# Hybrid decoder step: the tables for the sample states are built for two pairs of heads at a time, in two sets of buffers

### What is the reference?

```python
def wkv_scan(S0, r, w, k, v, kk, a):
    def step(S, inp):
        r_t, w_t, k_t, v_t, kk_t, a_t = inp
        sa = jnp.einsum('bhij,bhj->bhi', S, -kk_t)
        S = S * w_t[:, :, None, :] + sa[..., None] * (kk_t * a_t)[:, :, None, :] + v_t[..., None] * k_t[:, :, None, :]
        return S, jnp.einsum('bhij,bhj->bhi', S, r_t)
    xs = tuple(jnp.moveaxis(t.astype(F32), 1, 0) for t in (r, w, k, v, kk, a))
    S, ys = lax.scan(step, S0.astype(F32), xs)
    return S, jnp.moveaxis(ys, 0, 1)
```

### What was edited?

The tables are now written by `x_tables(p, k)` for both heads of a pair, those of V with k = 0 and those of U with k = 1. Even pairs use `khat`, odd pairs `vT`, a buffer of the same size whose earlier contents are no longer read (`x_buf`). The V tables of the first two pairs stand ahead of VectorE's wait for the read-out products (`ro_ps`), their U tables behind the output addition of the samples. From there VectorE adds and scales a pair (`sample_state`) and, after the first two of these, builds the four tables of the pair two further on. TensorE waits once for each pair, and issues even head and odd head with k = 0, then both with k = 1. The operations and their shapes and numbers are the same.

```diff
--- before.py
+++ after.py
@@ -269,6 +269,7 @@
         sq_half = part_max
         g2b, nfb = view(small0 + 9728, 2, D), view(small0 + 9728 + 2048, D)
         rho, khat, vT = PM[:, 0:NPAIR], PM[:, NPAIR:2 * NPAIR], PM[:, 2 * NPAIR:3 * NPAIR]
+        x_buf = (khat, vT)
         modD = scratch("modD", (NB + 1, 6 * D))
 
 
@@ -1403,6 +1404,19 @@
                     if m == 2 and i < NTP:
                         masked_pairs(i + 1, range(0, 2))
 
+            own = same[0:NSM, 3, 0:NSM:NS].unsqueeze(2).broadcast_to([NSM, NB, HD])
+
+            def x_tables(p, k):
+                for e in range(2):
+                    x = x_buf[p % 2][0:NSM, 2 * e + k, 0:512].rearrange("s (b i) -> s b i", b=NB)
+                    src = Ub[0:NSM, 2 * p + e] if k else TM[0][p][0:NSM, 0, 64 * e:64 * e + 64]
+                    ins = dve.tensor_tensor(x, src.unsqueeze(1).broadcast_to([NSM, NB, HD]), own, ALU.mult)
+                    if k:
+                        ins.then_inc(x_ready, 1)
+
+            dve.wait_ge(tm_out, 4 * NTT)
+            x_tables(0, 0)
+            x_tables(1, 0)
             dve.wait_ge(ro_ps, 2 + 1)
             dve.wait_ge(ro_out, 2 + 1)
             done(dve.tensor_tensor(Rb[0:NSM], Rb[0:NSM], psum[0:NSM, 5, :].rearrange("s (h i) -> s h i", h=H), ALU.add), r_out_s)
@@ -1410,23 +1424,21 @@
             dve.wait_ge(ro_out, 2)
             done(dve.tensor_tensor(YT[:, :, NP_:], psum[:, 6, 0:256].rearrange("p (a t) -> p a t", a=NPAIR),
                               ro_sb[:, 1].rearrange("p (a t) -> p a t", a=NPAIR), ALU.add), y_out)
-            own = same[0:NSM, 3, 0:NSM:NS].unsqueeze(2).broadcast_to([NSM, NB, HD])
+            def sample_state(p):
+                dve.wait_ge(x_ps, 2 * p + 2)
+                st = rho[:, p, 0:512]
+                then(dve.tensor_tensor(st, st, psum[:, p % 2, :], ALU.add))
+                st3 = st.rearrange("p (b i) -> p b i", b=NB)
+                done(dve.tensor_tensor(st3, st3, CC[:, p, NP_ + NS - 1:NT:NS].unsqueeze(2).broadcast_to([128, NB, HD]), ALU.mult), x_out)
+
             dve.wait_ge(u_out, NTP + 1)
-            for h in range(H):
-                if h >= 2:
-                    dve.wait_ge(x_ps, h - 1)
-                xv, xu = khat[0:NSM, 2 * (h % 2), 0:512], khat[0:NSM, 2 * (h % 2) + 1, 0:512]
-                dve.tensor_tensor(xv.rearrange("s (b i) -> s b i", b=NB),
-                                  TM[0][h // 2][0:NSM, 0, 64 * (h % 2):64 * (h % 2) + 64].unsqueeze(1).broadcast_to([NSM, NB, HD]), own, ALU.mult)
-                done(dve.tensor_tensor(xu.rearrange("s (b i) -> s b i", b=NB),
-                                       Ub[0:NSM, h].unsqueeze(1).broadcast_to([NSM, NB, HD]), own, ALU.mult), x_ready)
-                if h % 2 == 1:
-                    p = h // 2
-                    dve.wait_ge(x_ps, h + 1)
-                    st = rho[:, p, 0:512]
-                    then(dve.tensor_tensor(st, st, psum[:, p % 2, :], ALU.add))
-                    st3 = st.rearrange("p (b i) -> p b i", b=NB)
-                    done(dve.tensor_tensor(st3, st3, CC[:, p, NP_ + NS - 1:NT:NS].unsqueeze(2).broadcast_to([128, NB, HD]), ALU.mult), x_out)
+            x_tables(0, 1)
+            x_tables(1, 1)
+            for p in range(NPAIR):
+                sample_state(p)
+                if p < 2:
+                    x_tables(p + 2, 0)
+                    x_tables(p + 2, 1)
 
 
             for p in range(NPAIR):
@@ -2135,14 +2147,16 @@
                 pe.matmul(dst, TM[0][p][0:N, 0, sl], AT[0][0:N, h, 384:384 + N], start=True, stop=False)
                 ins = pe.matmul(dst, Ub[0:N, h, :], AT[0][0:N, h, 128:128 + N], start=False, stop=True)
             ins.then_inc(y_ps, 1)
-            for h in range(H):
-                p, sl = h // 2, slice(64 * (h % 2), 64 * (h % 2) + 64)
-                pe.wait_ge(x_ready, h + 1)
-                if h >= 4:
+            for p in range(NPAIR):
+                pe.wait_ge(x_ready, 2 * p + 2)
+                if p >= 2:
                     pe.wait_ge(x_out, p - 1)
-                xv, xu = khat[0:N, 2 * (h % 2), 0:512], khat[0:N, 2 * (h % 2) + 1, 0:512]
-                pe.matmul(psum[sl, p % 2, :], TM[0][p][0:N, 1, sl], xv, start=True, stop=False)
-                pe.matmul(psum[sl, p % 2, :], TM[0][p][0:N, 2, sl], xu, start=False, stop=True).then_inc(x_ps, 1)
+                for k in range(2):
+                    for e, sl in enumerate((slice(0, 64), slice(64, 128))):
+                        ins = pe.matmul(psum[sl, p % 2, :], TM[0][p][0:N, 1 + k, sl], x_buf[p % 2][0:N, 2 * e + k, 0:512],
+                                        start=(k == 0), stop=(k == 1))
+                        if k == 1:
+                            ins.then_inc(x_ps, 1)
 
             pe.wait_ge(y_out, NTP + 1)
             pe.wait_ge(s_out, NTP)
```

### Where does the old version spend its time?

One profiled execution on the slowest core, in us unless ns is written; L12 is line 12 of the kernel. 1 busy time (PEld: TensorE's weight loads), 2 busy tenths in 40 slices (PEclk: granted clock), 3 DMA queues, 4 the chain that ended last, 5 costly groups with the idle time before them and its releaser, 6 DMA issues.

```text
span 2028.3 us, 32968 instructions
## 1 busy us (share of the span) xinstructions
PE 1807.5 (89%) x12181; PEld 1200.2 (59%) x12181; DVE 646.3 (32%) x1279; ACT 403.4 (20%) x950; POOL 329.7 (16%) x545
## 2 busy tenths in 40 slices
PE   3899988699997699999799999889999999999967
PEld 0577732288883365555476754667666666666632
DVE  2421017534414655444000023841111111111147
ACT  1111014211112233444100001211111111111121
POOL 4000000054300200333000000002222222222210
PEclk9899997689976799999899999999999999999988
DMA  9112025300010505998802040239999999999976
GB/s 299 51 63 94 17 86 201 127 2 2 3 22 17 216 26 175 333 331 292 305 1 83 1 157 10 70 116 400 393 376 383 386 374 392 391 385 380 383 250 245
DMA packets 125607, 397.48 MB, mean 196 GB/s; under 512 B 29746, under 2 KB 31796, under 8 KB 103865
## 3 DMA queue, kind: packets, MB, share of 16 engines
q1 hardware_dynamic: 100218, 333.52, 43.6%
q0 software_dynamic: 25280, 62.46, 8.8%
HBM read 382.16 MB, written 36.54 MB: 206 GB/s over the span
## 4 chain that ended last, share of the span: by engine, by line
PE 71%; DMA 12%; DVE 10%; ACT 3%; issue 3%; SPq 1%; POOL 0%; ACTq 0%; DVEq 0%; POOLq 0%
PE psum L2489 11%; PE psum L2343 9%; DMA arena<-in_w_exp_up 9%; PE psum L1879 9%; PE psum L2354 3%; PE psum L2494 3%; PE psum L2519 3%; PE psum L2232 2%; PE psum L2286 2%; PE psum L1899 2%; PE psum L2248 2%; PE psum L2525 2%; PE psum L2250 2%; PE psum L2017 1%; SPq L392 1%
## 5 line engine op out<-in xcount | busy, mean ns | idle before, releaser
L2489 PE MATMUL psum<-arena 128*128 128x256 f32 x1024 | 231.5, 383 | 7.4 <-DMA arena<-in_w_exp_up 6.4
L2489 PEld LDWEIGHTS psum<-arena 128*128 128x128 f32 x1024 | 192.4, 190 | 58.2 <-issue 30.1
L2343 PE MATMUL psum<-arena 128*128 128x288 f32 x768 | 191.7, 412 | 14.5 <-DMA arena<-in_w_in 9.5
L1879 PE MATMUL psum<-arena 128*128 128x292 f32 (+1 forms) x736 | 184.4, 412 | 0.3 <-ACT arena L805 0.3
L2343 PEld LDWEIGHTS psum<-arena 128*128 128x128 f32 x768 | 148.1, 193 | 57.9 <-issue 15.1
L1879 PEld LDWEIGHTS psum<-arena 128*128 128x128 f32 (+1 forms) x736 | 137.4, 187 | 47.2 <-issue 5.5
L685 POOL TENSOR_TENSOR arena<-arena 64x256 f32<-64x256 f32 x102 | 75.1, 737 | 469.2 <-DVE arena L1350 421.7
L1739 DVE TENSOR_TENSOR arena<-arena,psum 128x256 f32<-128x256 f32 x64 | 22.8, 356 | 333.0 <-ACT arena L1117 333.0
L2494 PE MATMUL psum<-arena 128*64 128x256 f32 x1024 | 117.7, 379 | 2.1 <-issue 1.0
L2519 PE MATMUL psum<-arena 128*128 128x512 f32 x256 | 115.2, 592 | 0.0
L2494 PEld LDWEIGHTS psum<-arena 128*64 128x64 f32 x1024 | 84.3, 134 | 45.5 <-issue 23.6
(11 more groups left out here) (489 smaller groups left out, 2645.9 us busy)
## 6 DMA issues: line engine op xcount, KB each, us to landing
arena<-in_w_exp_gate SPq DMA_DIRECT2D x64, 1024.0 KB
arena<-in_w_exp_up SPq DMA_DIRECT2D x64, 1024.0 KB
arena<-in_w_exp_down SPq DMA_DIRECT2D x64, 1024.0 KB, 10.9
arena<-in_cache_v POOLq DMA_DIRECT2D x128, 256.0 KB, 5.6
arena<-in_cache_k SPq DMA_DIRECT2D x128, 256.0 KB, 5.5
arena<-in_w_ada SPq DMA_DIRECT2D x12, 2048.0 KB, 22.4
arena<-in_w_in SPq DMA_DIRECT2D x10, 2048.0 KB, 8.4
arena<-ykD SPq DMA_DIRECT2D x3, 3072.0 KB, 17.4
```

What stands on the lines that cost most here:

```text
L1879: ins = pe.matmul(psum[0:M, banks[k], 0:NCOL // 2], w[:, c, :], hT[:, c, NCOL // 2 * k:NCOL // 2 * (k + 1)], start=(c == 0), stop=(c == DC ...
L2343: ins = pe.matmul(psum[:, b0 + half, 0:NT // 2], w[:, a, col], src[:, a, NT // 2 * half:NT // 2 * (half + 1)], start=(a == 0), stop=(a == ...
L2489: ins = pe.matmul(psum[:, 2, EFF * k:EFF * k + EFF], hgT[0][:, c, :], wgu[0][:, k, c, :], start=(c == 0), stop=(c == DC - 1))
```

### How long did it take before?

| | |
|---|---|
| time, median of 3 (lowest to highest) | 2031.86 us (2029.8 to 2033.24) |
| the profiled execution's own time | 2030.01 us |
| its span in the trace | 2028.3 us |
| mean granted TensorE clock | 0.936 of full speed |
| busy: TensorE matmul / weight load | 1807.5 us / 1200.2 us |
| busy: VectorE / ScalarE / GpSimd | 646.3 us / 403.4 us / 329.7 us |

### What happened to the run time?

Faster: a run takes 0.77% less time than it did.

The changed kernel takes 2016.97 us (median; 2013.87 to 2021.38), the kernel before 2032.55 us in the runs beside it: a ratio of 0.9923, 95% interval 0.9906 to 0.9940, so between 12.2 and 19.1 us less. The profiled execution of the changed kernel took 2021.38 us, its span is 2019.7 us.

What follows compares the result with a forecast made beforehand. TensorE and VectorE taking turns bounds the stage; overlapping them cuts its path from 31.6 to 18.5 us, put at 13.0 us saved, giving 2019 us, 8 times in 10 between 2014 and 2024; faster 0.93.

Steps and rivals of the forecast that it cites:

- The turn-taking: In the stage at 612 to 644 us: TensorE and VectorE take turns, four rounds of 7.90 us, 31.6 us in all.
- A path without these turns: The stage with tables and states overlapping products: 18.5 us against 31.6, so 13.0 us saved.
- U tables of the first pair: First term of the new path: VectorE builds two U tables of pair 0, 1.3 us.
- its products with the handing over between the engines: Second term of the new path: pair 0's products on TensorE, 3.8 us.
- adding and scaling a state: Term of the new path on VectorE: 1.45 us each for the states of pairs 0, 1 and 3.
- a pair's four tables: Term of the new path on VectorE: 2.6 us each for the tables of pairs 2 and 3.
- the last products: Late term of the new path: pair 3's products, 3.8 us, with pair 2's state under them.
- the overlap: In the stage: the change takes no work away but overlaps the two engines' work, saving 13.0 us.
- the first two pairs' V tables: Ahead of the read-out: they move into VectorE's idle 21.41 us and cost nothing there.
- Issuing both heads' products in turn: TensorE's products of a pair: interleaving heads gives nothing by itself, since they already ran side by side.
- The strongest reason that the prediction gave against itself: Granted clock rises later or falls elsewhere, slowing norm and attention; could eat all 13 us, ending at 2033; no separate chance.
- The whole moved with the stage: Behind the stage: what follows is released by these engines and should move forward whole; no separate size.

### Why was the prediction right?

**The turn-taking was the limit.** The prediction was 2019 us, with 13.0 us saved (its own terms, 31.6 us less 18.5, give 13.1). Measured were 2016.97 us, 15.6 us below the kernel before. It said that TensorE and VectorE took turns, in four rounds of 7.90 us, one for each pair of heads: VectorE builds the pair's tables, waits 3.83 us for TensorE's products of them, adds these to the pair's state and scales it. A path without these turns, it said, is 13.0 us shorter. The stage that the change touches, from the start of the samples' output addition on VectorE to the end of the last scaling, shrank from 31.88 to 18.50 us, 13.38 us, with the same operations at the same durations. Each term came out about as it was put: U tables of the first pair 1.29 us (put at 1.3), its products with the handing over between the engines 3.79 (3.8), adding and scaling a state 1.46 (1.45), a pair's four tables 2.4 to 2.5 (2.6), the last products 3.88 (3.8).

**The main cause is that tables and states are now worked out while products run: it makes up 11.6 of the stage's 13.38 us, and it has two halves.** A pair's tables lie in places that no product still reads, and the addition no longer stands between products and the next tables. With one set of places and the old order the rounds were back at 7.75 us and the stage at 30.09 us, and the kernel, at 2029.42 us, could not be told from the kernel before. With one set and the next tables ahead of the addition the rounds were 6.37 us and the stage 25.94 us. Taken one after the other, from 31.88 us, the parts are therefore:

- 1.8 us (to 30.09): 1.3 us from the first pair's V tables built ahead, and 0.15 us in each of three rounds from writing four tables in a row and waiting once for each pair, which were not taken apart;
- 4.1 us (to 25.94): the order on VectorE;
- 7.4 us (to 18.50): the second set of places, and with it tables built two pairs ahead.

The prediction named the overlap, but did not see that part of it was to be had without a second buffer. What the order is worth once there are two sets was not tried.

**V tables built ahead are a small part.** The prediction let the first two pairs' V tables vanish in VectorE's idle time before the read-out. They do: that idle time fell from 21.41 to 18.83 us. But only pair 0's two tables had stood on the path; with the V tables put back behind the output addition the stage took 19.71 us, 1.2 us more.

**Issuing both heads' products in turn gives nothing.** The prediction said that they ran side by side already. The timeline of the kernel before, first pair, shows it. L2144 is a head's V product and L2145 its U product, two records each; the program issues all four of the even head, then those of the odd one:

```profile
...
613.50 2.44 PE L2144 MATMUL psum<-arena 64*64 64x512 f32 x3 [2.12 <-DVE arena L1421]
...
614.41 0.23 PEld L2145 LDWEIGHTS psum<-arena 64*64 64x64 f32 x1 [0.63 <-issue]
614.82 0.29 PEld L2144 LDWEIGHTS psum<-arena 64*64 64x64 f32 x2 [0.19 <-DVE arena L1421]
615.26 1.06 PE L2145 MATMUL psum<-arena 64*64 64x512 f32 x1
...
615.73 1.06 PE L2144 MATMUL psum<-arena 64*64 64x512 f32 x1
...
```

Three L2144 records begin within the 2.44 us from 613.50 us. The last of them, 1.11 us long, begins at 614.82 us, together with its weights, which had waited for the odd head's table. That is the odd head's first, and it begins ahead of 615.26, the even head's first L2145. With the products put back head by head, two pairs took 7.15 us and the stage 18.54 us. The Trainium skill (TensorE: Matmul & The Clock Gate, Part 3: Packing small matmuls) says that matmuls are strictly in order in start and end. Neither of these two traces agrees: by that rule, at an estimate from these records, the odd head would have begun three records of 0.85 us behind the even one, and a pair would have taken 6.3 us instead of 3.69. The Trainium skill (TensorEngine Tiling (Array Packing), Key Properties) says that different tiles of the array run weight loads and matmuls in parallel; these records agree with it.

**The clock took nothing back.** The strongest reason that the prediction gave against itself was a granted clock that rises later or falls elsewhere. Stretches of the changed kernel:

```profile
...
616.00:632.70 16.70, 14.38 (x33) 3.23 (x33) 11.63 (x19) 0.00 (x0) 0.00 (x0) 0.50 0.00 0
632.70:636.00 3.30, 3.29 (x18) 2.18 (x16) 1.38 (x2) 1.64 (x3) 0.00 (x0) 0.58 0.04 12
636.00:651.00 15.00, 11.90 (x49) 6.92 (x50) 5.55 (x9) 9.25 (x17) 0.00 (x0) 0.94 0.22 56
...
```

The clock stays at 0.50 of full speed, the level of 1.2 GHz, through the 64 x 64 products to 632.7 us, is 0.58 on average in the next 3.3 us, in which the transposes of the new states begin, and 0.94 behind. In the kernel before:

```profile
...
613.00:642.00 29.00, 19.79 (x32) 5.93 (x32) 13.61 (x21) 0.00 (x0) 0.00 (x0) 0.50 0.00 0
642.00:645.00 3.00, 3.00 (x16) 2.04 (x16) 1.39 (x2) 1.26 (x3) 0.00 (x0) 0.55 0.00 0
645.00:660.00 15.00, 11.86 (x52) 6.49 (x49) 5.18 (x9) 9.44 (x16) 0.00 (x0) 0.95 0.22 57
...
```

It rises at the same place in the program: in windows of 1 us, 2.6 us behind the first of these transposes before and 2.8 us after. From the norm's first product to the table load for the attention's exponentials both traces take the same 36.55 us (649.50 to 686.05 before, 640.12 to 676.67 after).

**The whole moved with the stage.** The parts behind the stage take 1384.6 us before and 1385.4 us after. The two spans differ by 8.6 us, not 13.4, because the profiled execution of the changed kernel, at 2021.38 us the longest of its six, came to the stage 4.0 us later. That lateness is older than anything the change touches: the first products between tokens (L1988 before, L2000 after) already begin at 394.6 and 399.0 us, 4.4 us apart.

```profile
...
L1988 PE MATMUL psum<-arena x320: 218/272/581, 394.6 to 559.1; 64*128 64x128 f32 x128, 64*64 64x64 f32 x32
...
```

```profile
...
L2000 PE MATMUL psum<-arena x320: 218/272/579, 399.0 to 563.5; 64*128 64x128 f32 x128, 64*64 64x64 f32 x32
...
```

Of the lateness, 2.0 us are there at about 40 us from the start (the same VectorE operation begins at 40.38 and 42.39 us), and 2.8 us come in one stretch between the same two VectorE operations: it took 28.33 us before (305.07 to 333.40), at a mean granted clock of 0.85, and 31.17 us after (307.03 to 338.20), at 0.77. TensorE's busy time in it is longer by 3.5 us. The stretches behind it give back 0.8 us. Between the traces of all six kernels, the stage begins anywhere from 605.83 to 618.38 us. Beside that scatter, some luck is in a median that lies within 2.0 us of the forecast; the stage, 13.38 us against 13.0, is what bears the prediction out. The medians differ by 15.6 us, 2.2 us more than the stage gives, and the kernels with one part altered also lie some microseconds below what their stages give (2021.87 us with one set and tables first, where 5.9 us less in the stage would be about 2026). The intervals, where there are several executions, are 3.5 to 7 us to either side and hold both; whether the part ahead of the stage became a little faster as well stays open.

### What carries over to other kernels?

Where two engines are both partly idle and one waits for the other in every round, sum the round from the rows as a path: the gain of a second set of buffers is what comes off that path, not what comes off an engine's busy time. Look first at the order on the engine that does two jobs: building the next input ahead of clearing the last output cost no memory here and gave 4.1 us of 13.4; the second set, on top of it, gave 7.4. Check whether small products already run side by side before reordering them for it.

### What did the runs show of the hardware that was not expected?

Products of 64 x 64 that write different halves of the partitions did not keep to program order here: the odd head's first record began at 614.82 us, ahead of an even head's record issued earlier that began at 615.26. The time ahead of the stage differs by up to 12.6 us between profiled executions whose program is the same up to the sample tables, nearly as much as the change itself is worth; in the two traces compared above, 2.8 us went with a granted clock of 0.77 instead of 0.85 in one stretch of some 30 us. It took the trace, stage by stage, to size the parts.
